# Mixture-of-experts steps of 512, 1024, 1024 and 1024 inner features in place of seven of 512

### Which function is being tuned?

```python
def swiglu(h, wg, wu, wd):
    return (jax.nn.silu(h @ wg) * (h @ wu)) @ wd

def moe_swiglu(h, router, wg, wu, wd):
    logits = (h @ router).astype(jnp.float32)
    top_val, top_idx = lax.top_k(logits, TOP_K)          # 2 of 8
    probs = jax.nn.softmax(top_val, axis=-1)
    combine = jnp.einsum('bske,bsk->bse', jax.nn.one_hot(top_idx, N_EXPERTS, dtype=jnp.float32), probs)
    out = jnp.zeros(h.shape, jnp.float32)
    for e in range(N_EXPERTS):
        out = out + combine[..., e:e + 1] * swiglu(h, wg[e], wu[e], wd[e]).astype(jnp.float32)
    return out.astype(h.dtype)
```

### What was edited?

The expert's inner features go in steps of 512, 1024, 1024 and 1024. In a wide step a panel holds one block of 128 input rows, 1024 gate and 1024 up columns (runs of 4 KB, before 2 KB), so it has eight gate and up panels and four down panels. A down panel is one transfer in which each partition reads two neighbouring rows (a run of 8 KB, before two transfers with runs of 4 KB), and the turned values are laid out to match. A wide step's products fill one PSUM pair and half of the other; Silu and multiply take it in two pieces each. The turned values have two buffers, used in turn. The first expert's slot work is gathered in its second step. At the end the relay transfers are gone: the pick matrix is also turned into partitions 96 to 127, and the scatter reads the fourth column group's results where they lie.

```diff
-EXP_F = 512
-EXP_STEPS = F_EXP // EXP_F
+WIDTHS = (512, 1024, 1024, 1024)
+EXP_STEPS = len(WIDTHS)
+STEP_AT = [sum(WIDTHS[:s]) for s in range(EXP_STEPS)]
+UPS = [8 if w == 1024 else 4 for w in WIDTHS]
+DOWNS = [w // 256 for w in WIDTHS]
+SINCE = [DOWNS[s - 1] for s in range(EXP_STEPS)]
+STEP_PANEL = [sum(UPS[:s]) + sum(SINCE[:s]) for s in range(EXP_STEPS)]
...
-EXP_PANELS = 6 * EXP_STEPS
+EXP_PANELS = sum(UPS) + sum(DOWNS)
...
-X_SG, X_HID, X_HIDT, X_HXS, X_ROWS, X_OUT = 8192, 8576, 8960, 9344, 10112, 11136
-X_PICKS = X_OUT
+X_SG, X_HID, X_HIDT, X_HXS, X_ROWS, X_OUT = 8192, 8960, 9728, 11264, 12032, 13056
+X_PICKS = X_HXS
...
-        gate_up = pairs[0][:, 0:768].rearrange("p (r g n) -> p r g n", g=2, n=128)
+        def places_of(s):
+
+            pieces = ((pairs[0], 0, 4), (pairs[1], 4, 2)) if WIDTHS[s] == 1024 else ((pairs[0], 0, 3),)
+            return [(pair[:, 0:n * 256].rearrange("p (r g n) -> p r g n", g=2, n=128), at * 128, n) for pair, at, n in pieces]
...
+        LANDS = []
+        for s in range(EXP_STEPS):
+            LANDS += [32] * UPS[s] + [16] * SINCE[s]
+        LANDS = LANDS[DOWNS[-1]:] + LANDS[:DOWNS[-1]]
 
         def exp_in(j, s, k):
 
             slot = exp_slot(j, s, k)
-            use = 0 if opening(j, s) else j * (EXP_PANELS // XRING) + (6 * s - 2 + k) // XRING
-            return raw_in[slot], (use + (EXP_USE0[slot] + 1)) * 32
+            if opening(j, s):
+                return raw_in[slot], (EXP_USE0[slot] + 1) * 32
+            here = STEP_PANEL[s] - DOWNS[-1] + k
+            so_far = sum(LANDS[q] for q in range(here + 1) if q % XRING == slot)
+            first = EXP_USE0[slot] * 32 + (16 if UPS[0] - DOWNS[-1] <= slot < UPS[0] else 0)
+            return raw_in[slot], j * sum(LANDS[slot::XRING]) + (first + so_far)
...
             def exp_up(j, e, s):
 
-                for k in range(4):
+                for k in range(UPS[s]):
                     panel, landed = exp_free(j, s, k)
-                    v = panel.rearrange("p (k g n) -> p k g n", k=2, g=2)
+                    rows = 1024 // UPS[s]
+                    v = panel.rearrange("p (k g n) -> p k g n", k=rows // 128, g=2)
                     for g, w in enumerate((mg, mu)):
-                        sp.dma_start(v[:, :, g, :], w[bass.ds(e, 1), k * 256:(k + 1) * 256, s * EXP_F:(s + 1) * EXP_F]
+                        sp.dma_start(v[:, :, g, :], w[bass.ds(e, 1), k * rows:(k + 1) * rows, STEP_AT[s]:STEP_AT[s] + WIDTHS[s]]
                                      .rearrange("a (k p) n -> p (a k) n", p=128)).then_inc(landed, 16)
 
             def exp_down(j, s0, e, s):
-                for q in range(2):
-                    r = s * EXP_F + q * 256
-                    panel, landed = exp_free(j, s0, 4 + q)
-                    v = panel.rearrange("p (k n) -> p k n", n=D)
-                    src = md[bass.ds(e, 1), r:r + 256, :].rearrange("a (k p) n -> p (a k) n", p=128)
-                    for k in range(2):
-                        sp.dma_start(v[:, k:k + 1, :], src[:, k:k + 1, :]).then_inc(landed, 16)
+                for q in range(DOWNS[s]):
+                    r = STEP_AT[s] + q * 256
+                    panel, landed = exp_free(j, s0, UPS[s0] + q)
+                    sp.dma_start(panel.rearrange("p (k n) -> p k n", n=D),
+                                 md[bass.ds(e, 1), r:r + 256, :].rearrange("a (p k) n -> p (a k) n", k=2)).then_inc(landed, 16)
...
-            for t in range(TILES - 1):
-                sp.wait_ge(S["oe_lo_done"], t // 2 + 1)
-                for part in (oe_hi, oe_lo):
-                    v = part.bitcast(f32)
-                    sp.dma_start(v[t * TILE:(t + 1) * TILE, 768:1024], v[CAP:128, t * 256:(t + 1) * 256]).then_inc(last_relaid, 16)
...
-                act.wait_ge(panel_used, exp_at(j, s, 3) + (EXP_BASE + 1))
+                act.wait_ge(panel_used, exp_at(j, s, UPS[s] - 1) + (EXP_BASE + 1))
                 act.wait_ge(S["hid_done"], j * EXP_STEPS + (DENSE_STEPS + s))
-                nc.scalar.activation(ar3(X_SG, 3, 128), gate_up[:, :, 0, :], ACT.Silu).then_inc(S["gu_silu"], 1)
+                for v, o, n in places_of(s):
+                    ins = nc.scalar.activation(ar3(X_SG + o, n, 128), v[:, :, 0, :], ACT.Silu)
+                ins.then_inc(S["gu_silu"], 1)
 
             def pickT_copy():
                 act.wait_ge(S["pick_turned"], 1)
                 nc.scalar.activation(pickT[0:CAP, :, :].rearrange("p b t -> p (b t)"), pairs[0][0:CAP, 0:256], ACT.Copy)\
                    .then_inc(S["pickT_done"], 1)
+                nc.scalar.activation(act_hi[CAP:128, 0:768], pairs[1][CAP:128, 0:768], ACT.Copy).then_inc(S["pickT_done"], 1)
...
-                    if s == 3 and not first:
+                    if s == 2 and not first:
...
+                wide = WIDTHS[s] == 1024
                 for k in range(KT):
                     if opening(j, s) and k == 4:
                         pe.wait_ge(S["hx_done"], 1)
-                    if k % 2 == 0:
-                        pe.wait_ge(*exp_in(j, s, k // 2))
-                    v = raw(exp_slot(j, s, k // 2)).rearrange("p (k g c n) -> p k g c n", k=2, g=2, n=128)[:, k % 2, :, :, :]
-                    for r in range(TILES - 1):
+                    panel = k if wide else k // 2
+                    if wide or k % 2 == 0:
+                        pe.wait_ge(*exp_in(j, s, panel))
+                    v = raw(exp_slot(j, s, panel))
+                    if not wide:
+                        v = v[:, (k % 2) * 1024:(k % 2 + 1) * 1024]
+                    v = v.rearrange("p (g c n) -> p g c n", g=2, n=128)
+                    rounds = 6 if wide else 3
+                    for r in range(rounds):
                         for c in range(TILES):
-                            t, chunk = (c, r) if c < TILES - 1 else (r, TILES - 1)
-                            ins = pe.matmul(pairs[0][c * TILE:(c + 1) * TILE, r * 256:(r + 1) * 256],
+                            if c < TILES - 1:
+                                t, chunk = c, r
+                            elif wide:
+                                t, chunk = r // 2, 6 + r % 2
+                            else:
+                                t, chunk = r, 3
+                            o = (r % 4) * 256
+                            ins = pe.matmul(pairs[r // 4][c * TILE:(c + 1) * TILE, o:o + 256],
                                             hx[:, k, t * TILE:(t + 1) * TILE], v[:, :, chunk, :],
-                                            start=(k == 0 and r != 1), stop=(k == KT - 1), skip_group_check=True)
-                    if k % 2:
+                                            start=(k == 0 and r % 2 == 0), stop=(k == KT - 1), skip_group_check=True)
+                    if wide or k % 2:
                         ins.then_inc(panel_used, 1)
 
             def exp_down(j, s0, k0, s, parts=False):
 
                 pe.wait_ge(S["hid_turned"], j * EXP_STEPS + s0)
-                for f in range(EXP_F // 128):
-                    if f % 2 == 0:
-                        pe.wait_ge(*exp_in(j, s0, k0 + f // 2))
-                    v = raw(exp_slot(j, s0, k0 + f // 2)).rearrange("p (k n) -> p k n", n=D)[:, f % 2, :]
-                    for r in range(TILES - 1):
-                        for c in range(TILES):
-                            t, chunk = (c, r) if c < TILES - 1 else (r, TILES - 1)
-                            o = X_HIDT + f * CAP + t * TILE
-                            ins = pe.matmul(aux[c * TILE:(c + 1) * TILE, r * 256:(r + 1) * 256], ar(o, TILE),
-                                            v[:, chunk * 256:(chunk + 1) * 256], start=(s == 0 and f == 0 and r != 1),
-                                            stop=(s == EXP_STEPS - 1 and f == 3), skip_group_check=True)
-                        if parts and f == 3 and r:
-                            ins.then_inc(S["part_down"], 1)
-                    if f % 2 and not (parts and f == 3):
+                for q in range(DOWNS[s]):
+                    pe.wait_ge(*exp_in(j, s0, k0 + q))
+                    v = raw(exp_slot(j, s0, k0 + q)).rearrange("p (k n) -> p k n", n=D)
+                    for i in range(2):
+                        last = q == DOWNS[s] - 1 and i == 1
+                        for r in range(TILES - 1):
+                            for c in range(TILES):
+                                t, chunk = (c, r) if c < TILES - 1 else (r, TILES - 1)
+                                o = X_HIDT + (s % 2) * 768 + (2 * q + i) * CAP + t * TILE
+                                ins = pe.matmul(aux[c * TILE:(c + 1) * TILE, r * 256:(r + 1) * 256], ar(o, TILE),
+                                                v[:, i, chunk * 256:(chunk + 1) * 256],
+                                                start=(s == 0 and q == 0 and i == 0 and r != 1),
+                                                stop=(s == EXP_STEPS - 1 and last), skip_group_check=True)
+                            if parts and last and r:
```

(87 more changed lines are left out.)

### What did one profiled run look like?

How to read it: one execution, slowest core, us unless ns; L and a number is a source line. 1 busy time by engine, 2 the same in 40 slices (tenths; PEclk the granted TensorE clock), 3 DMA queues, 4 the chain that set the end, 5 groups by cost and what they waited for, 6 DMA issues and landing times.

```text
span 1773.5 us, 48458 instructions
## 1 busy us (share of the span) xinstructions
PE 1689.9 (95%) x21059; PEld 1196.5 (67%) x21059; DVE 955.3 (54%) x2102; ACT 488.2 (28%) x619; POOL 66.8 (4%) x120
## 2 busy tenths in 40 slices
PE   8999999999999999999999989989899899898996
PEld 8987777999989877776665545545455455454553
DVE  6998976545479989755333333423423324234235
ACT  5366764533354666642000000000000000000001
POOL 0200000000002000000000000000000000000000
PEclk9999999999999999999999999999999999999998
DMA  7644545655346545449999999999999999999994
GB/s 255 202 155 142 173 161 179 228 180 181 119 136 195 163 156 165 153 162 369 392 387 384 386 384 387 382 378 380 381 385 381 380 385 382 378 379 378 385 383 168
DMA packets 244331, 501.05 MB, mean 283 GB/s; under 512 B 21040, under 2 KB 54016, under 8 KB 244000
## 3 DMA queue, kind: packets, MB, share of 16 engines
q1 hardware_dynamic: 237936, 479.86, 75.2%
q0 software_dynamic: 6192, 18.07, 3.6%
HBM read 487.92 MB, written 6.96 MB: 279 GB/s over the span
## 4 chain that ended last, share of the span: by engine, by line
PE 80%; DVE 13%; issue 3%; ACT 2%; DMA 1%; SPq 0%; DVEq 0%; ACTq 0%
PE pair L1524 34%; PE pair L1041 24%; PE aux L1541 17%; DVE lo_ring L1612 4%; PE aux L1041 3%; DVE arena L1730 1%; ACT hi_ring L612 1%; DVE arena L1870 1%; DVE arena L1856 1%; DVE small L1869 1%; DMA raw_ring<-in_w_in 0%; DVE arena L1801 0%; PE aux L1504 0%; PE aux L1285 0%; DVE arena L1749 0%
## 5 line engine op out<-in xcount | busy, mean ns | idle before, releaser
L2234 DVE STREAM_TRANSPOSE arena<-arena 32x96 f32<-32x96 f32 x896 | 241.7, 270 | 241.1 <-PE aux L1541 229.9
L1524 PE MATMUL pair<-late_ring,hx 128*32 128x256 f32 x4512 | 269.3, 393 | 37.0 <-issue 36.9
L1612 DVE TENSOR_TENSOR lo_ring<-raw_ring,hi_ring 128x2048 fp32r<-128x2048 f32 (+2 forms) x107 | 237.0, 2215 | 59.2 <-ACT hi_ring L612 58.4
L965 ACT ACTIVATE arena<-pair 128x384 f32<-128x384 f32 x56 | 27.5, 490 | 843.3 <-PE pair L1524 843.3
L1524 PEld LDWEIGHTS pair<-late_ring,hx 128*32 128x32 f32 x4512 | 146.2, 114 | 151.5 <-issue 55.3
L1041 PE MATMUL pair<-hT_lo,hi_ring 128*128 128x256 f32 (+1 forms) x848 | 239.4, 282 | 4.1 <-DVE hT_lo L1653 4.1
L1041 PE MATMUL pair<-hT_hi,hi_ring 128*128 128x256 f32 (+1 forms) x848 | 240.1, 283 | 0.0
L1041 PE MATMUL pair<-hT_hi,lo_ring 128*128 128x256 f32 (+1 forms) x848 | 240.1, 283 | 0.0
L612 ACT ACTIVATE hi_ring<-raw_ring 128x2048 fp32r<-128x2048 f32 (+2 forms) x107 | 198.1, 1855 | 107.2 <-PE pair L1041 77.5
L2218 DVE TENSOR_TENSOR arena<-pair,arena 128x384 f32<-128x384 f32 x56 | 31.2, 558 | 364.1 <-ACT arena L965 364.1
L1524 PE MATMUL pair<-arena,hx 128*32 128x256 f32 x3120 | 176.6, 379 | 1.2 <-DVE arena L2218 1.2
(11 more groups left out here) (329 smaller groups left out, 2017.4 us busy)
## 6 DMA issues: line engine op xcount, KB each, us to landing
raw_ring<-in_w_in SPq DMA_DIRECT2D x120, 512.0 KB, 4.5
late_ring<-in_md SPq DMA_DIRECT2D x100, 512.0 KB, 10.9
late_ring<-in_mg SPq DMA_DIRECT2D x94, 512.0 KB, 9.3
late_ring<-in_mu SPq DMA_DIRECT2D x94, 512.0 KB, 12.8
arena<-in_mg SPq DMA_DIRECT2D x65, 512.0 KB, 9.7
arena<-in_mu SPq DMA_DIRECT2D x65, 512.0 KB, 12.6
arena<-in_md SPq DMA_DIRECT2D x62, 512.0 KB, 11.0
raw_ring<-in_mg SPq DMA_DIRECT2D x49, 512.0 KB, 9.6
```

The lines of the kernel that those rows point to most:

```text
L965: nc.scalar.activation(ar3(X_SG, 3, 128), gate_up[:, :, 0, :], ACT.Silu).then_inc(S["gu_silu"], 1)
L1524: ins = pe.matmul(pairs[0][c * TILE:(c + 1) * TILE, r * 256:(r + 1) * 256], hx[:, k, t * TILE:(t + 1) * TILE], v[:, :, chunk, :], start=(k ...
L1612: nc.vector.tensor_tensor(lo_ring[:, h, 0:cols], raw(slot)[:, 0:cols], hi_ring[:, h, 0:cols].bitcast(f32), ALU.subtract).then_inc(lo_ready, 1)
L2234: ins = nc.vector.transpose(out, src[:, :, f * TILE:(f + 1) * TILE])
```

### What were the times without the change?

| what | value |
|---|---|
| time, median of 3 (lowest, highest) | 1774.96 us (1774.05, 1776.06) |
| the profiled execution's own time | 1775.49 us |
| its span in the trace | 1773.5 us |
| TensorE matmul (PE) busy | 1689.9 us, 95% |
| VectorE (DVE) busy | 955.3 us, 54% |
| ScalarE (ACT) busy | 488.2 us, 28% |
| transfers over the span | 501.05 MB, mean 283 GB/s |
| gate and up matmuls (L1524) from late_ring / arena / raw_ring, busy | 269.3 / 176.6 / 133.0 us |
| down matmuls (L1541) from late_ring, busy | 141.2 us |
| block transposes of the turned values (L2234), busy | 241.7 us |

### Faster or slower?

Change in run time: +0.32%.

The changed kernel takes 1779.98 us (median of 20 runs, 1774.46 to 1788.06) against 1774.58 us (20 runs, 1772.65 to 1776.55): ratio 1.0032, 95% interval 1.0022 to 1.0043. It is slower by 5.4 us where 24 us less was forecast, and its times spread over 13.6 us where those of before spread over 3.9 us. The profiled execution took 1777.73 us, its span is 1775.9 us.

The account below looks back on a forecast made before the run. The prediction took TensorE's products, 108.8 us per expert, as the floor once transfers ran faster. From 1775 us it took 20 us at the loop's turns and 4 us at the end: about 1751 us, range 1730 to 1770.

Parts of the forecast that it names:

- That memory only just kept up: Expert stage before the change: transfers at 382 GB/s with a full queue need 115 us per expert, against a 117.4 us period.
- That runs of 4 and 8 KB would move the data faster, near 410 GB/s: Expert stage: longer runs bring an expert's weights in about 107 us, so the queue is no longer always full.
- a fetch of code that competes with the transfers: Turn of the expert loop: the forecast's explanation of TensorE's unnamed 6.01 us gap, said to compete with the full queue.
- with free transfer engines it and the slow clock after it should shrink by roughly a third to a half, 3 us per turn, 20 us in all: Turn of the expert loop: gain claimed for the gap and lower clock, called the least certain term.
- the number of turns as seven: Expert loop: gap and lower clock were put at some 8.5 us per turn, seven turns, about 60 us.
- At the end, 4 us were forecast: Kernel's end: second buffer gains 3 us, the 3.3 us relay wait goes, longer scatter and added turns return about 2 us.
- The way of being slower that was named: Wide steps: larger transfers land late, TensorE waits about 1 us at each of 24, gap unchanged, 1790 us; slower overall 0.07.

### Why was the prediction wrong?

**The main cause.** TensorE set the pace of the expert stage, and it lost its time at the jump back of its own loop over the experts, not to late weights. An expert's products take 108.8 us, the period of the old kernel was 117.6 us, and the rest was a gap of 5.8 to 6.5 us at each of six jumps and the lower clock behind it. The change made the weights arrive faster and left the jump where it was. With TensorE's loop written out, the changed kernel took 1736.45 us in place of 1779.98; the old kernel with the same edit took 1772.14 us in place of 1774.49, since there the transfers bound next. The change is thus worth 35.7 us that the jump hides.

**Why it was even slower, by 5.4 us.** Other steps mean other code, and the loop's code now began at another place. After the jump TensorE got through 34 matmul records of the trace, stopped a second time for 1.0 to 1.7 us, and the low clock lasted longer. Moving the unchanged loop code by 96 instructions, with 24 tiny products near the start, removed the second stop: 1769.07 us, 10.9 us less than the changed kernel and 5.4 us less than the old one at its side. Moving the old kernel's code by 60 instructions gave it the same second stop, at 33 records instead of 63, and made it 12.5 us slower, 1787.73 us. The Trainium skill, "Runtime: NRT & Kernel Launch", section "Instruction fetch mechanics", says that code is refilled in 16 KiB blocks of 256 instructions, that TensorE's instruction memory holds 2048 instructions, and that a taken branch to a page of code outside the current window of two pages stops the engine until that page is fetched. This case's traces agree on the blocks: the instruction queue moved 2.90 MB in 177 packets, 16.4 KB each, and 60 instructions, two for each matmul record with its weight load, moved the stop by 30 records. No run here shows how much code TensorE holds.

In the two profiled executions the spans are 1773.5 and 1775.9 us, 2.4 us apart: 3.5 us more in the six periods, 0.9 less at the end and 0.2 less ahead of the first jump. The remaining 3 us between the medians come from executions longer than the profiled one, of which no trace was kept.

**Step by step.**

- That memory only just kept up was right. In the old kernel without the jump, TensorE's gaps became named waits for data, the transfers moved 383 GB/s with their queue 99.7% busy, and the time fell by 2.4 us.
- That runs of 4 and 8 KB would move the data faster, near 410 GB/s, was about right: 398 GB/s over the stage when TensorE's loop was written out, in slices of 370 to 414. SyncE's waits for free panels went from 23 to 528 us.
- The forecast took the gap for a fetch of code that competes with the transfers. The step that failed was "with free transfer engines it and the slow clock after it should shrink by roughly a third to a half, 3 us per turn, 20 us in all". The gap went from 5.8 to 6.5 us down to 4.8 to 5.0 us, a second stop took it back, and the six periods came to 708.9 us against 705.3 (1040.58 to 1745.91), 3.5 us more in place of 20 less. The mechanism was not wrong in kind: with the weight transfers of the loop cut to 128 columns the gap was 2.1 to 2.9 us and the kernel took 1742.25 us. But the engines aren't free at the moment of the jump. Up to then TensorE has been freeing panels, and in the gap the queue moved 406 GB/s, 100% busy. The slack of faster transfers comes afterwards. A mean rate over a whole expert says nothing of that moment. Why the gap still became some 1.2 us shorter, no run shows.
- The forecast took the number of turns as seven; there are six jumps back between seven passes, and a seventh gap of another kind behind the loop.
- At the end, 4 us were forecast: 3 from the second buffer of turned values, about 1 from the relays. The wait for the turned values was to shrink from 5.5 to 2.5 us, but TensorE still stands for 5.2 us, now with nothing named. It is not the loop's jump: with the loop written out the gap was 5.8 us, and with the loop's weight transfers cut it stayed at 5.2. At this place TensorE reads the number of surplus passes and branches around their loop; whether that is the cause, no run shows. The relay wait of 3.3 us did go, and the added turns of the pick took some of it back, as forecast: with the relays alone put back the kernel took 1781.24 us, and its end 34.1 us in the profile in place of 31.9. For the whole end, take the time from the start of this gap to the end of the span, less the down products still to come: 22.4 us before (27.6 - 5.2) and 21.5 after (31.9 - 10.4), 0.9 us gained.
- The way of being slower that was named, TensorE waiting for data at each wide step, didn't occur: no wait for a weight panel is in the profile after. Its price was also added up wrong: 24 us more and 4 us less than 1775 are 1795, not 1790. That the length of the code before the loop could move the time by 10 us was not thought of at all.

**The spread.** In the profiled execution four of the six turns ran the 155 records behind the second stop in 8.6 us and two in 10.3 and 10.4. These are the windows of 5 us behind the gaps at 1270.65 and 1624.71 us (busy us with counts, then granted clock, share of transfers, GB/s):

```profile
1275.00:1280.00 5.00, 4.47 (x34) 1.78 (x34) 0.00 (x0) 0.00 (x0) 0.00 (x0) 0.50 0.90 356
1280.00:1285.00 5.00, 4.06 (x76) 2.50 (x80) 0.00 (x0) 0.00 (x0) 0.00 (x0) 0.98 0.62 220
```

```profile
1629.00:1634.00 5.00, 4.46 (x34) 1.78 (x34) 0.00 (x0) 0.00 (x0) 0.00 (x0) 0.50 0.93 366
1634.00:1639.00 5.00, 3.99 (x45) 1.90 (x48) 0.00 (x0) 0.00 (x0) 0.00 (x0) 0.54 0.35 112
```

After the gap the granted clock is 0.50, the lower of the two levels, 1.2 GHz. The higher level, 2.4 GHz, comes back during the second stop or only some 5 us after it, which is 1.7 us per turn. Over the runs of the changed kernel the mean clock goes with the time: 0.982 at 1774.46 us, 0.974 at 1788.06 us. With the second stop shifted away the spread was 3.1 us. That the number of such slow turns makes the whole spread of 13.6 us is likely but not shown: the old kernel with its code shifted also had two of six turns of 10.3 and 10.5 us in its profile, and its four runs lay within 1.1 us.

### What carries over to other kernels?

When two limits lie close together, lift both or expect nothing: take each away in turn and see which wait takes its place. A gap that the profile puts down to no one, once per pass at the same place, may well be the loop's own jump; writing the loop out on that one engine tests it in one line. Compare times of two versions of a looped kernel only after looking at where their stops fall, because a shift of the code alone made one of these two kernels 10.9 us faster and the other 12.5 us slower.

### What was not expected of the hardware?

- The jump back of a long loop cost TensorE 9.4 us per turn in the changed kernel (118.1 - 108.8), clock included. With the second stop shifted away it was 7.4 us (116.2 - 108.8), with light transfers 4.1 us (112.9 - 108.8), and with the loop written out nothing: one expert began 108.78 us after the last (1033.00 to 1141.78), and of the 17.4 us that six periods took beyond their products, 13.4 are named waits for data.
- 60 instructions added in the old kernel, some 900 us ahead of the loop, cost 12.5 us; 96 others in the changed kernel gained 10.9 us, net of the 3.5 us that they took themselves.
- A gap can change its name and nearly keep its length: behind the loop TensorE stood 5.5 us "for VectorE" and now stands 5.2 us for nothing named.
